# Hybrid encoder block on eight cores: two xT buffers and the next group's projections spread over other stages

## The chip, the cores and the metric

The kernel runs on the 8 cores of one Trainium2 chip. Each core computes one batch element of 4096 tokens on its own; the cores exchange nothing. The metric is the device time in microseconds (us) of the slowest core. Below, PE is TensorE, DVE VectorE, ACT ScalarE, POOL GpSimd and SP the queue that starts most transfers.

## The reference

```
proj = x @ w_in                      # x: 4096 x 1024 per core
conv_a, conv_b, q, k, v, qi, ki, wi, g_conv, g_attn = split(proj)
conv_out = silu(layer_norm(causal_conv31(conv_a * sigmoid(conv_b)))) @ w_conv_out
iscore = sum_h relu(rope(qi_h) . rope(layer_norm(ki))) * wi_h    # 8 indexer heads of 64
idx    = top_256(iscore over keys of this chunk of 64 and earlier ones)
attn_out = softmax(q . k[idx]) v[idx] @ w_attn_out               # 8 heads of 64
merged = sigmoid(g_conv + b0) * conv_out + sigmoid(g_attn + b1) * attn_out
x = layer_norm(alpha * x + merged @ w_out)
x = layer_norm(alpha * x + square(relu(x @ w_ff_in)) @ w_ff_out)  # 1024 -> 4096 -> 1024
```

## The kernel before

A core walks over 16 groups `g` of 256 tokens, each of two sub-blocks `s` of 128 rows. The keys, values and index keys of all earlier groups stay in SBUF, so that the score and attention stages grow with `g`. All weights stream in every group: 40 chunks of 1 MB, cast to bf16 once at the start into `wscr`, are loaded by SP into three slots `wslot` in the order of the list `order`; `next_chunk` asks for the chunk two places ahead, and SP waits in its own queue until a slot's last reader is done. For one group the stages are:

- `P_a`: 16 transposes of x into `xT`, the rotated indexer queries `qiT` (chunks 6 and 7, eight blocks of eight matmuls, multiplied by DVE into `s4a` and `rtmp`, added by POOL), and for each `s` the weights `wsc` and the normalised, rotated index key, put into `kiT`.
- `P_b`: conv inputs `u`, `qT`, the keys `KT`, and the values `Vp`; 26 yields, seven chunks.
- `indexer_a(s)`: eight heads for each 512 keys; a matmul into `pX`, ReLU by ACT into one of two `relu_t`, and a weighted sum into `iscore` by DVE. One yield for each head.
- `bisect(s)`: the top-256 threshold by 22 iterations; in each DVE counts one part of `iscore` against `t_mid` and ACT the other part by Sign, both writing `junk`, then three tiny DVE operations give the next `t_mid`.
- `indexer_b(s)`: the mask, transposed into `big16`. `attention(s)`: one yield for each 128 keys, of 18 matmuls and two exponentials of 128x512 (`PT`); then `attention_tail(s)`.
- `conv_taps`: four blocks of 31 matmuls, and `conv_ln`.
- `M_step`: eight merge blocks (24 matmuls, two sigmoids, two multiplications and a POOL addition through the one `s4a`), the output projection and the first LayerNorm, LN1, which ends on POOL.
- `F_step`: transposes of x, 32 F blocks (eight matmuls, ReLU by ACT into `rtmp`, square by POOL into `big16`), 128 matmuls of 512 columns into `pO`, and the second LayerNorm, LN2; 53 yields.

Every engine executes its instructions in the order in which the Python code emits them. What lies beside what is therefore decided by the generators: `interleave_until(ga, gb, na, nb)` emits `na` yields of the first and `nb` of the second in turn until the first ends, and `run` then emits what is left of the second. A helper records each operation, so that nearly all instructions have line 130 (transfers 153). Dependencies are kept per tile: a reader of any part of `s4a` or `xg` waits for the last writer of any part. The order of a period before, from the end of the second attention of group `g` on, is: `M_step(g)`, `P_a(g+1)`, `indexer_a(0)` and `bisect(0)` of `g+1` with `F_step(g)` and then `P_b(g+1)` as filler; the rest of the filler; `indexer_b(0)`; `indexer_a(1)` and `bisect(1)` with `attention(0)` and `conv_taps` as filler; `attention_tail(0)`, `conv_ln`, `indexer_b(1)`, and `attention(1)` alone.

Of the kernel before, what the change touches and what calls it, by code (L numbers as in the profile page):

```python
# [279 lines left out]
def build_program(L, topk):  # L280
# [20 lines left out]
    with ExitStack() as st:  # L301
# [194 lines left out]
        def P_a(g):  # L496
            xt = xg[g % 2]
            t0 = g * G
            transposes_to(xt, xT.t, xT)
            run(rope_proj(g, 6, qiT, lambda j: qiT.t[:, j, :]))  # L500
            wch = next_chunk(9)
            for s in range(NSUB):
                p = nextpx()
# [17 lines left out]
                fw.op("vector", lambda h, s=s: h.tensor_tensor(kB.t[:, 0:32], kn.t[:, 32:64], ropeTg.t[:, s, 64:96], op=ALU.mult),  # L521
                      reads=[kn, ropeTg], writes=[kB])
                fw.op("vector", lambda h, s=s: h.tensor_tensor(kB.t[:, 32:64], kn.t[:, 0:32], ropeTg.t[:, s, 96:128], op=ALU.mult),
                      reads=[kn, ropeTg], writes=[kB])
                fw.op("vector", lambda h: h.tensor_tensor(kr2.t[:, 0:64], kA.t[:, :], kB.t[:, :], op=ALU.add), reads=[kA, kB], writes=[kr2])
                fw.op("vector", lambda h: h.tensor_tensor(kr2.t[:, 64:128], kA.t[:, :], kB.t[:, :], op=ALU.add), reads=[kA, kB], writes=[kr2])
# [415 lines left out]
```

How the kernel before makes its waits and increments, by code:

```python
        def thunk(h, waits=waits, eng=eng, mname=mname, margs=margs, mkw=mkw):  # L127
            for e2, s in waits:
                h.wait_ge(e2.sem, s)
            getattr(h, mname)(*margs, **mkw).then_inc(eng.sem, 1)
# [19 lines left out]
        def thunk(h, waits=waits, pe=pe, o_ap=o_ap, i_ap=i_ap):  # L150
            for e2, s in waits:
                h.wait_ge(e2.sem, s)
            h.dma_start(out=o_ap, in_=i_ap).then_inc(pe.sem, 16)
# [12 lines left out]
                def body(h):  # L166
                    for th in eng.ops:
                        th(h)
                    if name == "sync":
                        for pe, s in final_waits:
                            h.wait_ge(pe.sem, s)
```

## Time and profile before

| | |
|---|---|
| median of 3 runs | 6794.8 us (6751.8 to 6819.3) |
| profiled execution | 6802.4 us, span of its slowest core 6800.9 us |
| PE matmuls busy | 3916.3 us (58%) |
| PE weight loads busy | 2427.7 us (36%) |
| DVE busy | 2991.2 us (44%) |
| ACT busy | 2844.3 us (42%) |
| POOL busy | 1035.5 us (15%) |
| mean rate of the DMA engines | 117 GB/s |
| ACT table loads | 113, 1.28 us each |
| granted TensorE clock, mean of the core | 0.743 |

### The profile page before, as it was taken

The page shows a single profiled execution, that of the slowest core. Times are in us where ns is not written, and L with a number is a line of the kernel's source. Part 1 is how long each engine was busy: PE and PEld are TensorE (multiplying, and loading weights), DVE is VectorE, ACT ScalarE, POOL GpSimd, SP SyncE. Part 2 cuts the span into 40 slices and gives each one's busy share as a digit, 9 for nine tenths or more (in the row PEclk, how much of TensorE's full clock was granted, in tenths as well). Part 3 has the DMA queues.
Part 4 walks back from the last instruction along what each step waited for, and adds up shares of the span by engine and source line. Part 5 has one row for each costly group of instructions (what it writes and reads, how often), then busy time and mean ns, then how long its engine had stood idle before and what let it go on. Part 6 is the DMA issues. An engine that isn't in the chain of part 4 may idle for free.

```text
span 6800.9 us, 95253 instructions; the slowest of 8 cores (6735.5 to 6800.9 us)
## 1 busy us (share of the span) xinstructions
PE 3916.3 (58%) x28432; PEld 2427.7 (36%) x28432; DVE 2991.2 (44%) x6429; ACT 2844.3 (42%) x5097; POOL 1035.5 (15%) x1167
## 2 busy tenths in 40 slices
PE   0147565757565647656565665655646646656656
PEld 0134343434333434333333433333324324334333
DVE  0013333434344544435455364653763654645641
ACT  0012223232434344444545445454564564564562
POOL 1002121212020212012020210201202102102102
PEclk9667776767676867777786876877868768668668
DMA  9974443525242423324132231422402303303304
GB/s 122 132 148 158 148 167 109 185 90 182 87 157 75 174 96 137 139 87 158 68 144 96 102 142 58 153 96 87 158 32 106 139 32 125 120 32 131 112 26 155
DMA packets 117033, 792.79 MB, mean 117 GB/s; under 512 B 12464, under 2 KB 21040, under 8 KB 29232
## 3 DMA queue, kind: packets, MB, share of 16 engines
q1 hardware_dynamic: 110256, 727.98, 30.2%
q0 software_dynamic: 6272, 58.72, 6.0%
q8 instruction: 238, 3.90, 0.2%
q14 instruction: 267, 2.19, 0.1%
HBM read 811.82 MB, written 58.72 MB: 128 GB/s over the span
## 4 chain that ended last, share of the span: by engine, by line
PE 39%; ACT 16%; DVE 15%; issue 9%; POOL 7%; DMA 6%; another core or an unknown queue 5%; DVEq 1%; ACTq 1%; POOLq 0%; SPq 0%
PE ps_pX L130 29%; PE ps_pO L130 10%; DMA sb_wslot<-wscr 6%; ACT sb_junk L130 5%; DVE sb_iscore L130 4%; POOL sb_xg L130 3%; ACT sb_relu_t L130 3%; POOL sb_big L130 2%; DVE sb_small L130 2%; ACT sb_rtmp L130 2%; ACT sb_PT L130 2%; DVE sb_stats L130 1%; POOL sb_acc L130 1%; ACT L130 1%
## 5 line engine op out<-in xcount | busy, mean ns | idle before, releaser
L130 PE MATMUL ps_pX<-sb_xT,sb_wslot 128*128 128x256 bf16 x6144 | 851.0, 306 | 896.0 <-DMA sb_wslot<-wscr 505.4
L130 ACT ACTIVATE sb_junk<-sb_iscore,sb_t_mid 128x208 uint8<-128x208 f32 (+29 forms) x660 | 860.5, 1304 | 689.5 <-DVE sb_t_mid L130 689.5
L130 PEld LDWEIGHTS ps_pX<-sb_xT,sb_wslot 128*128 128x128 bf16 x6144 | 660.1, 109 | 1074.3 <-issue 934.0
L130 DVE TENSOR_SCALAR_CACHE_REDUCE sb_junk<-sb_iscore,sb_t_mid 128x176 uint8<-128x176 f32 (+29 forms) x660 | 848.4, 1285 | 78.8 <-DVE sb_t_mid L130 3.1
L130 DVE SCALAR_TENSOR_TENSOR sb_iscore<-sb_relu_t,sb_wsc,sb_iscore 128x512 f32<-128x512 f32 (+2 forms) x1008 | 734.4, 729 | 334.1 <-ACT sb_relu_t L130 238.1
L130 ACT ACTIVATE sb_relu_t<-ps_pX 128x512 f32<-128x512 f32 (+3 forms) x1152 | 629.6, 562 | 270.0 <-DVE sb_iscore L130 162.2
L130 PE MATMUL ps_pX<-sb_s4a,sb_wslot 128*128 128x256 bf16 x4096 | 577.5, 295 | 213.9 <-ACT sb_rtmp L130 119.9
L130 ACT ACTIVATE sb_PT<-ps_pX 128x512 bf16<-128x512 f32 x1056 | 565.9, 603 | 148.5 <-PE ps_pX L130 142.0
L130 PE MATMUL ps_pO<-sb_wslot,sb_big 128*128 128x512 bf16 x2048 | 507.7, 416 | 112.5 <-POOL sb_big L130 112.5
L130 PEld LDWEIGHTS ps_pX<-sb_s4a,sb_wslot 128*128 128x128 bf16 x4096 | 401.4, 104 | 401.6 <-issue 333.8
L130 POOL TENSOR_TENSOR sb_big<-sb_rtmp 128x256 bf16<-128x256 f32 x512 | 362.4, 708 | 911.8 <-ACT sb_rtmp L130 614.3
L130 PE MATMUL ps_pX<-sb_big,sb_identB 128*128 128x512 bf16 x1056 | 427.3, 497 | 42.7 <-ACT sb_big L130 42.4
L130 POOL TENSOR_TENSOR sb_xg<-sb_xg,sb_lnbc 128x1024 f32<-128x1024 f32 x128 | 299.6, 2341 | 966.7 <-DVE sb_xg L130 957.5
L130 PE MATMUL ps_pX<-sb_qT,sb_KT 64*128 64x128 bf16 x4224 | 296.2, 260 | 206.2 <-ACT sb_relu_t L130 204.9
L130 ACT ACTIVATE sb_small_ln<-sb_small_ln,sb_epsT 128x1 f32<-128x1 f32 x96 | 28.3, 294 | 882.2 <-DVE sb_small_ln L130 882.0
L130 PEld LDWEIGHTS ps_pO<-sb_Vp,sb_PT 128*128 128x128 bf16 x4224 | 254.5, 113 | 379.9 <-issue 335.6
L130 PE MATMUL ps_pO<-sb_Vp,sb_PT 128*128 128x65 bf16 x4224 | 304.0, 215 | 140.2 <-ACT sb_PT L130 137.8
L130 PE MATMUL ps_pTb<-sb_identB,sb_attn 128*128 128x128 bf16 x128 | 16.5, 272 | 619.8 <-DVE sb_attn L130 619.8
L130 POOL TENSOR_TENSOR sb_acc<-sb_acc,sb_cmean 128x256 f32<-128x256 f32 x64 | 49.2, 768 | 2075.1 <-ACT sb_cmean L130 2012.4
L130 PEld LDWEIGHTS ps_pO<-sb_wslot,sb_big 128*128 128x128 bf16 x2048 | 213.8, 105 | 402.9 <-issue 257.4
L130 PE MATMUL ps_pX<-sb_kiT,sb_qiT 64*128 64x512 bf16 (+3 forms) x1152 | 302.3, 482 | 71.7 <-ACT sb_PT L130 35.4
L130 ACT ACT_TABLE_LOAD x113 | 145.0, 1283 | 370.1 <-DVE sb_small_ln L130 221.1
(91 smaller groups left out, 4342.7 us busy)
## 6 DMA issues: line engine op xcount, KB each, us to landing
sb_wslot<-wscr SPq DMA_DIRECT2D x640, 1024.0 KB, 5.9
wscr<-wall POOLq DMA_DIRECT2D x40, 1024.0 KB, 206.5
sb_lnbc<-lnbc SPq DMA_DIRECT2D x32, 1024.0 KB, 6.2
sb_xg<-x SPq DMA_DIRECT2D x16, 1024.0 KB, 8.0
out<-sb_xg POOLq DMA_DIRECT2D x16, 1024.0 KB, 13.9
sb_ropeFg<-ropeF SPq DMA_DIRECT2D x16, 256.0 KB, 3.8
sb_ropeTg<-ropeT SPq DMA_DIRECT2D x16, 128.0 KB, 3.5
sb_cvec<-cvec SPq DMA_DIRECT2D x1, 87.0 KB, 1.9
```

The source lines that it names most:

```text
L130: getattr(h, mname)(*margs, **mkw).then_inc(eng.sem, 1)
```

## The change

`xT` becomes two buffers, taken by the parity of the group. `P_a` becomes a generator, and `M_step` and `P_a` get yields. `P_a(g+1)` is now emitted as the last filler of `indexer_a(1)` and `bisect(1)` of group `g`, behind `attention(0)` and `conv_taps`. `attention(1)`, its tail, `M_step(g)`, `F_step(g)` and `P_b(g+1)` form one chain of filler for `indexer_a(0)` and `bisect(0)` of group `g+1`. The load of the next x and the order of the weight chunks follow. To make room for the second `xT`, the tile `kB` goes (its two halves are written into `kr2`, which is then added in place) and `small` shrinks from 64 to 16 columns.

```diff
-        xT = fw.sb("xT", [128, 8, G], BF16)
+        xTs = [fw.sb("xT%d" % i, [128, 8, G], BF16) for i in range(2)]
...
-        order = PA_ORDER + PB_ORDER + list(range(36, 40))
+        order = PA_ORDER + PB_ORDER
         for gg in range(NG):
-            order += list(range(10, 20))
+            order += list(range(36, 40))
             if gg + 1 < NG:
                 order += PA_ORDER
-            order += list(range(20, 36))
+            order += list(range(10, 20)) + list(range(20, 36))
             if gg + 1 < NG:
-                order += PB_ORDER + list(range(36, 40))
+                order += PB_ORDER
...
         def P_a(g):
             xt = xg[g % 2]
             t0 = g * G
-            transposes_to(xt, xT.t, xT)
-            run(rope_proj(g, 6, qiT, lambda j: qiT.t[:, j, :]))
+            xTg = xTs[g % 2]
+            transposes_to(xt, xTg.t, xTg)
+            yield
+            for _ in rope_proj(g, 6, qiT, lambda j: qiT.t[:, j, :]):
+                yield
...
+        load_x(0)
+        load_tabs(0)
+        load_ln(0)
+        run(P_a(0))
+        fns = CIA(0)
+        filler = P_b(0)
+        interleave_until(fns["indexer_a"](0), filler, na=3, nb=1)
+        interleave_until(fns["bisect"](0), filler, na=1, nb=2)
+        run(filler)
+        for g in range(NG):
+            last = (g + 1 == NG)
+            if not last:
+                load_x(g + 1)
             fns["indexer_b"](0)
-            filler = chain(fns["attention"](0), fns["conv_taps"]())
+            parts = [fns["attention"](0), fns["conv_taps"]()]
+            if not last:
+                parts.append(P_a(g + 1))
+            filler = chain(*parts)
             interleave_until(fns["indexer_a"](1), filler, na=4, nb=1)
             interleave_until(fns["bisect"](1), filler, na=1, nb=2)
             run(filler)
             fns["attention_tail"](0)
             fns["conv_ln"]()
             fns["indexer_b"](1)
-            run(fns["attention"](1))
-            fns["attention_tail"](1)
...
-            M_step(g)
-            if g + 1 < NG:
-                P_a(g + 1)
+            parts = [fns["attention"](1), gen_call(fns["attention_tail"], 1), M_step(g), F_step(g)]
+            if not last:
+                parts.append(P_b(g + 1))
+            filler = chain(*parts)
+            if not last:
                 fns = CIA(g + 1)
-                CIA_first(g + 1, fns, chain(F_step(g), P_b(g + 1)))
-                CIA_rest(g + 1, fns)
-            else:
-                run(F_step(g))
+                interleave_until(fns["indexer_a"](0), filler, na=3, nb=1)
+                interleave_until(fns["bisect"](0), filler, na=1, nb=2)
+            run(filler)
```

The first place is the queue of ACT at the end of `bisect(0)` of group 14, the group whose Sign has 2000 columns. The rows of before run from the last iterations of the loop to the first mask copy of `indexer_b(0)`; `sb_rtmp` is the ReLU of an F block, `sb_small_ln` a square root of a LayerNorm, `sb_s4a<-ps_pX` a sigmoid of P_b, `sb_Vp` a copy of V.

```order
L130 ACTIVATE sb_rtmp<-ps_pX 128x256 x2
L130 ACTIVATE sb_junk,sb_t_sg<-sb_iscore,sb_t_mid 128x2000 x10
L130 ACTIVATE sb_small_ln<-sb_small_ln,sb_epsT 128x1 x2
L130 ACTIVATE sb_junk,sb_t_sg<-sb_iscore,sb_t_mid 128x2000
L130 ACTIVATE sb_s4a<-ps_pX 128x256 x2
L130 ACTIVATE sb_junk,sb_t_sg<-sb_iscore,sb_t_mid 128x2000
L130 ACTIVATE sb_s4a<-ps_pX 128x256 x2
L130 ACTIVATE sb_junk,sb_t_sg<-sb_iscore,sb_t_mid 128x2000 x4
L130 CAST sb_Vp<-ps_pX 128x8x64 x2
L130 COPY sb_big<-ps_pTb 128x1024 x3
```

The same loop in the changed kernel, from its last merge block on (`sb_s4a<-ps_pX,sb_cvec` is a sigmoid of M_step, `CAST sb_s4a` the copy of F_step's transposes); nine rows of Sign and ReLU like the two shown stand where the middle is left out of this piece.

```order
L130 ACTIVATE sb_s4a<-ps_pX,sb_cvec 128x256 x4
L130 ACTIVATE sb_junk,sb_t_sg<-sb_iscore,sb_t_mid 128x2000 x3
L130 ACTIVATE sb_small_ln<-sb_small_ln,sb_epsT 128x1 x2
L130 ACTIVATE sb_junk,sb_t_sg<-sb_iscore,sb_t_mid 128x2000
L130 CAST sb_s4a<-ps_pX 128x4x128 x4
L130 ACTIVATE sb_rtmp<-ps_pX 128x256
L130 ACTIVATE sb_junk,sb_t_sg<-sb_iscore,sb_t_mid 128x2000
L130 ACTIVATE sb_rtmp<-ps_pX 128x256 x2
```

```order
L130 ACTIVATE sb_junk,sb_t_sg<-sb_iscore,sb_t_mid 128x2000
L130 ACTIVATE sb_rtmp<-ps_pX 128x256 x13
L130 ACTIVATE sb_small_ln<-sb_small_ln,sb_epsT 128x1 x2
L130 ACTIVATE sb_s4a<-ps_pX 128x256 x4
L130 CAST sb_Vp<-ps_pX 128x8x64 x2
```

Before, the last F block lies ten iterations ahead of LN2 and half of P_b lies inside the loop; now 11 F blocks (13 less the two of the last iteration), the second half of F_step, LN2 and all of P_b stand behind the last Sign, and M_step, LN1 and the transposes stand inside the loop.

The second place is the queue of ACT in `indexer_a(0)` of group 14: the first cycles, before.

```order
L130 ACTIVATE sb_relu_t<-ps_pX 128x512 x3
L130 CAST sb_s4a<-ps_pX 128x4x128 x4
L130 ACTIVATE sb_relu_t<-ps_pX 128x512 x3
L130 ACTIVATE sb_rtmp<-ps_pX 128x256
L130 ACTIVATE sb_relu_t<-ps_pX 128x512 x3
```

And in the changed kernel (`sb_PT` are the exponentials of the second attention of group 13).

```order
L130 ACTIVATE sb_relu_t<-ps_pX 128x512 x3
L130 ACTIVATE sb_PT<-ps_pX 128x512 x4
L130 ACTIVATE sb_relu_t<-ps_pX 128x512 x3
L130 ACTIVATE sb_PT<-ps_pX 128x512 x2
L130 ACTIVATE sb_relu_t<-ps_pX 128x512 x3
```

Where one ReLU of 256 columns stood between three indexer heads, two exponentials of 512 columns stand now.

## Rows read from the trace of the kernel before

**Rows 1.** Profile page, part 1: busy us, share of the span, instructions
```profile
PE 3916.3 (58%) x28432; PEld 2427.7 (36%) x28432; DVE 2991.2 (44%) x6429; ACT 2844.3 (42%) x5097; POOL 1035.5 (15%) x1167
```
**Rows 2.** By stretch: length, busy of PE, PEld, DVE, ACT, POOL (count), clock, DMA, GB/s
```profile
5592.00:5632.00 40.00, 37.04 (x497) 22.27 (x496) 1.22 (x4) 30.88 (x57) 0.00 (x0) 0.88 0.01 2
5632.00:5682.00 50.00, 32.35 (x235) 23.49 (x233) 13.72 (x28) 10.59 (x20) 10.45 (x10) 0.88 0.52 189
5682.00:5709.00 27.00, 11.26 (x85) 8.30 (x85) 9.39 (x34) 3.58 (x10) 7.58 (x6) 0.69 0.49 195
5709.00:5766.00 57.00, 43.66 (x243) 23.39 (x243) 45.67 (x64) 42.47 (x88) 17.73 (x20) 0.83 0.22 75
...
5776.00:5865.00 89.00, 55.79 (x299) 32.25 (x300) 68.81 (x131) 51.37 (x63) 17.78 (x18) 0.76 0.46 168
5865.00:5879.00 14.00, 12.55 (x98) 9.05 (x97) 6.18 (x15) 1.17 (x2) 5.82 (x8) 1.00 0.78 288
5886.00:5966.00 80.00, 52.85 (x353) 21.84 (x350) 43.48 (x64) 53.10 (x98) 0.00 (x0) 0.50 0.00 1
```
**Rows 3.** The same table: two whole transitions, `indexer_a(1)` of group 8, end stages
```profile
800.00:1029.00 229.00, 159.54 (x1013) 102.87 (x1012) 76.32 (x233) 57.60 (x143) 54.37 (x62) 0.79 0.50 177
2946.00:3199.00 253.00, 170.62 (x1254) 110.06 (x1252) 119.35 (x257) 98.39 (x191) 56.97 (x62) 0.84 0.44 158
3203.00:3250.00 47.00, 31.52 (x210) 12.91 (x207) 26.02 (x39) 32.70 (x62) 0.00 (x0) 0.50 0.02 8
6704.00:6745.00 41.00, 30.68 (x252) 22.93 (x250) 0.00 (x0) 12.26 (x32) 18.98 (x31) 0.97 0.64 222
6745.00:6776.00 31.00, 29.62 (x128) 12.84 (x128) 2.36 (x4) 0.00 (x0) 0.61 (x1) 0.92 0.45 170
5827.00:5879.00 52.00, 29.78 (x212) 22.09 (x211) 33.90 (x67) 18.04 (x23) 16.25 (x14) 0.77 0.51 188
```
**Rows 4.** Order of time, ACT in `indexer_a(1)` of group 14: start, us, instructions, idle
```profile
5895.57 0.60 ACT L130 ACTIVATE sb_relu_t<-ps_pX 128x512 f32<-128x512 f32 x1 [0.53 <-DVE sb_iscore L130]
...
5896.42 0.60 ACT L130 ACTIVATE sb_relu_t<-ps_pX 128x512 f32<-128x512 f32 x1 [0.26 <-DVE sb_iscore L130]
```
**Rows 5.** Order of time, DVE: successive counts, `bisect(0)` and `bisect(1)` of group 14
```profile
5779.01 2.00 DVE L130 TENSOR_SCALAR_CACHE_REDUCE sb_junk<-sb_iscore,sb_t_mid 128x1712 uint8<-128x1712 f32 x1
...
5782.51 2.00 DVE L130 TENSOR_SCALAR_CACHE_REDUCE sb_junk<-sb_iscore,sb_t_mid 128x1712 uint8<-128x1712 f32 x1
...
5802.86 2.00 DVE L130 TENSOR_SCALAR_CACHE_REDUCE sb_junk<-sb_iscore,sb_t_mid 128x1712 uint8<-128x1712 f32 x1
...
5805.92 2.00 DVE L130 TENSOR_SCALAR_CACHE_REDUCE sb_junk<-sb_iscore,sb_t_mid 128x1712 uint8<-128x1712 f32 x1
...
5827.84 1.99 DVE L130 TENSOR_SCALAR_CACHE_REDUCE sb_junk<-sb_iscore,sb_t_mid 128x1712 uint8<-128x1712 f32 x1
...
5842.48 1.99 DVE L130 TENSOR_SCALAR_CACHE_REDUCE sb_junk<-sb_iscore,sb_t_mid 128x1712 uint8<-128x1712 f32 x1
...
5983.20 2.05 DVE L130 TENSOR_SCALAR_CACHE_REDUCE sb_junk<-sb_iscore,sb_t_mid 128x1760 uint8<-128x1760 f32 x1
...
5987.18 2.05 DVE L130 TENSOR_SCALAR_CACHE_REDUCE sb_junk<-sb_iscore,sb_t_mid 128x1760 uint8<-128x1760 f32 x1
```
**Rows 6.** Order of time, merge blocks of group 13: ACT, DVE, next ACT
```profile
5644.66 1.04 ACT L130 ACTIVATE sb_s4a<-ps_pX,sb_cvec 128x256 f32<-128x256 f32 x2 [2.08 <-POOL sb_mergedT L130]
...
5645.81 0.95 DVE L130 TENSOR_TENSOR sb_s4a<-ps_pX,sb_s4a 128x256 f32<-128x256 f32 x2 [2.16 <-PE ps_pX L130]
...
5647.78 1.04 ACT L130 ACTIVATE sb_s4a<-ps_pX,sb_cvec 128x256 f32<-128x256 f32 x2 [2.08 <-PE ps_pX L130]
```
**Rows 7.** Order of time, LN1 of group 13 and `P_a` of group 14
```profile
5682.05 2.58 ACT L130 CAST sb_xT<-ps_pX 128x512 bf16<-128x512 f32 x4
...
5683.82 4.83 POOL L130 TENSOR_TENSOR sb_xg<-sb_xg,sb_lnbc 128x1024 f32<-128x1024 f32 x2 [3.98 <-DVE sb_xg L130]
...
5702.70 0.45 PE L130 MATMUL ps_pX<-sb_identF,sb_kr 128*128 128x128 f32 x1 [4.28 <-DVE sb_kr L130]
```

More of the change, by code:

```diff
@@ L338, in build_program @@
         kA = fw.sb("kA", [128, 64], F32)
-        kB = fw.sb("kB", [128, 64], F32)
         kr2 = fw.sb("kr2", [128, 128], F32)
         wsc = fw.sb("wsc", [128, NSUB, 8], F32)
-        small = fw.sb("small", [128, 64], F32)
+        small = fw.sb("small", [128, 16], F32)
         steps = fw.sb("steps", [128, nb], F32)
@@ L520, in P_a @@
                       reads=[kn, ropeTg], writes=[kA])
[L521 to L526, printed above, removed]
+                fw.op("vector", lambda h, s=s: h.tensor_tensor(kr2.t[:, 64:96], kn.t[:, 32:64], ropeTg.t[:, s, 64:96], op=ALU.mult),
+                      reads=[kn, ropeTg], writes=[kr2])
+                fw.op("vector", lambda h, s=s: h.tensor_tensor(kr2.t[:, 96:128], kn.t[:, 0:32], ropeTg.t[:, s, 96:128], op=ALU.mult),
+                      reads=[kn, ropeTg], writes=[kr2])
+                fw.op("vector", lambda h: h.tensor_tensor(kr2.t[:, 0:64], kA.t[:, :], kr2.t[:, 64:128], op=ALU.add), reads=[kA, kr2], writes=[kr2])
+                fw.op("vector", lambda h: h.tensor_tensor(kr2.t[:, 64:128], kA.t[:, :], kr2.t[:, 64:128], op=ALU.add), reads=[kA, kr2], writes=[kr2])
                 p2 = nextpx()
@@ L534, in P_b @@
             t0 = g * G
+            xTg = xTs[g % 2]
             wch = next_chunk(0)
@@ L559, in P_b @@
                     fw.op("tensor", lambda h, p=p, kc=kc, s=s, wch=wch: h.matmul(
-                        p.t[:, 0:512], xT.t[:, kc, s * 128:(s + 1) * 128], wch.t[:, kc * 512:(kc + 1) * 512],
-                        start=(kc == 0), stop=(kc == 7)), reads=[xT, wch], writes=[p])
+                        p.t[:, 0:512], xTg.t[:, kc, s * 128:(s + 1) * 128], wch.t[:, kc * 512:(kc + 1) * 512],
+                        start=(kc == 0), stop=(kc == 7)), reads=[xTg, wch], writes=[p])
                 kt = g * NSUB + s
@@ L768, in M_step @@
             xt = xg[g % 2]
+            xTg = xTs[g % 2]
             for j in range(8):
@@ L875, in interleave_until, with gen_call @@
                         break
-        def CIA_first(g, fns, filler):
-            interleave_until(fns["indexer_a"](0), filler, na=3, nb=1)
-            interleave_until(fns["bisect"](0), filler, na=1, nb=2)
-            run(filler)
-        def CIA_rest(g, fns):
+        def gen_call(fn, *args):
+            fn(*args)
+            yield
+        assert NSUB == 2
+        load_x(0)
[11 more added lines that the diff above has]
+                load_x(g + 1)
             fns["indexer_b"](0)
-            filler = chain(fns["attention"](0), fns["conv_taps"]())
+            parts = [fns["attention"](0), fns["conv_taps"]()]
+            if not last:
+                parts.append(P_a(g + 1))
+            filler = chain(*parts)
             interleave_until(fns["indexer_a"](1), filler, na=4, nb=1)
```

32 lines of the change are left out of this document (13 added, 19 removed).

## The prediction

> **What bounds the kernel now.** I first read the stage table of one whole group transition, from the second attention of group 13 to the last V projection of group 14 [rows 2], because the page's engine shares average over stages with different limits: no engine is busy for much more than half of the span [rows 1]. The reader should see three kinds of stage in it. In the first three rows (40, 50 and 27 us: second attention, merge with the first LayerNorm, P_a) nothing runs beside the stage; DVE is busy for 1 us in 40, then 14 in 50, then 9 in 27. In the next (57 us, `indexer_a(0)`) and in the one from 5776 (89 us, `bisect(0)`) the DVE is busy 80 and 77 per cent, and here F_step and half of P_b of the other group are hidden. Then only 14 us of P_b stand alone. Transitions 1 to 2 and 7 to 8 take 229 and 253 us as a whole [rows 3], 13 to 14 the 287 us that [rows 2] cover.
>
> A bisection iteration is a chain DVE count, ACT sign, three tiny DVE operations. Successive starts of the count show its price by what is interleaved [rows 5]: 3.06 us with only TensorE work beside it, 3.50 with two F blocks, 3.98 with two attention steps (0.87 above the 3.11 that a bare one with that count of 2.05 would take), 14.64 with the two LayerNorm halves. Since ACT and DVE take their queues in order, all that a filler gives ACT or DVE lengthens the chain; what it gives TensorE alone is free. So the best filler is one heavy on TensorE and light on ACT and DVE. That is the second half of F_step, 128 wide matmuls which alone take 31 us [rows 3] with 4 additions on DVE.
>
> **The change, part by part.** The yields that the two loops of a transition offer are unchanged: one for three indexer yields (21 at 13 to 14), then two in each of 22 iterations. Before they took 53 yields of F_step and 12 of P_b. Now 28 yields of second attention, 1 tail and 14 of M_step come first, so 65 - 43 = 22 are left: the transposes and 21 of 32 F blocks. All else of F_step and all of P_b stand alone behind the bisection, as the order of ACT shows.
>
> *Removed* at 13 to 14: the 40, 50 and 27 us as stages of their own, and the old lengths of the two loops and the rest, 287 us in all. P_a comes back in `bisect(1)`, which had 13 iterations to spare.
>
> *indexer_a(0) beside the second attention.* No such stage exists before; the nearest is `indexer_a(1)` beside the first attention: 80 us for 16 cycles of four indexer heads and one attention step, 5.0 us each [rows 2]. The next head's ReLU follows after 0.85 us [rows 4], so with three heads a cycle is 5.0 - 0.87 = 4.1 us, and 64 / 3 = 21.3 cycles are 87 us, against 57 with F blocks as filler. For 7 to 8 the row is 47 us for 10 cycles [rows 3]: 4.7 - 0.87 = 3.83, times 13.3 = 51 us. For 1 to 2 I take the same 3.83, times 5.3 = 20 us. Lower bound at 13 to 14: ACT's own work, 64 ReLUs of 0.60 and 42 exponentials of 0.54, 61 us; upper bound: the two apart, 57 + 21 x 1.3 = 84, and 5 for alternation, 89. I take the value near the upper one, since its neighbour stage ran with the granted clock at 0.50, which is 1.2 GHz throughout, while F filler had 0.83 and the attention alone 0.88 [rows 2].
>
> The Trainium skill (Perfetto Trace Analysis, Optimization Strategy) says that regimes with different most-contended engines may gain from being interleaved. By that rule this stage would fall to the ACT bound. The rows here speak against it: `indexer_a(1)` is exactly such an interleaving, and ACT is busy in only 53 of its 80 us.
>
> *bisect(0) at 13 to 14*, 22 iterations: 3.5 with two attention steps at 3.95 = 14; tail and the Sigmoid table 4.6 (an estimate: 40 us less 28 steps of 1.3 leaves 3.6, and one for the table); 4 with two merge blocks each. A block alone takes 3.12 us, sigmoid to sigmoid through DVE and POOL, because s4a is one buffer [rows 6]; in an iteration the count (2.00) and 1.06 of small steps come first, then one round of 3.12 and one more pair of multiplications, 0.95: 7.1 a pair, 28 us. Two iterations with the output projection 11.5 (an estimate: the 50 us row less 25 for eight blocks and 11.5 for LayerNorm leaves 13). LayerNorm 14.6, from LN2's row. Then one new wait: F_step's transposes read what POOL writes last in LN1 (4.8 us), followed by four ACT casts and the first F block; ACT takes them ahead of the next sign. Before, P_a and the first indexer heads stood between and hid this. 5.1 + 3.6 + 1.7 = 10.4 for that iteration [rows 7]; least 3.1, if it is hidden. Last, 10 iterations of two F blocks at 3.5 = 35. Sum 118, against 89.
>
> *Alone behind it*: 11 F blocks of 41 / 32 = 1.28 us, 14; the second half of F_step 31 [rows 3]; LN2 and P_b. From the end of F_step's matmuls to the last V projection the old trace needs 52 us beside the bisection [rows 3]; the next weight chunks wait in SP's queue behind the LayerNorm table load, which waits for POOL, and that stays. I take 50. Sum 95, against 14.
>
> *P_a in bisect(1)*: ACT casts 2.6 less the 1 us of DVE steps they cover, 1.7; eight rope multiplications, each half of the 0.95 that two of the same size take [rows 6], with a POOL wait in each pair of the second half, 5; two chains for the index key, 4.3 us for which TensorE waits for the key and about 0.9 for its transpose and ACT's cast, with one table load of 1.28, 11.7 [rows 7]. Together 18, where 27 stood; least 9, the DVE work alone [rows 2], most 27. Its weight chunks and x are requested early enough: SP's x load now stands ahead of the conv chunks and the previous output store left long before.
>
> Sum for 13 to 14: 87 + 1.5 for the first steps + 10 for the maximum and minimum + 118 + 95 + 18 = 330, that is +43 us.
> For 7 to 8 the count shrinks to 2.00 x 2176 / 3712 = 1.17 and a bare iteration to 2.3: 51 + 1.5 + 7 + 105 (1.5 attention pairs at 3.2, 4.6, 25.4, 11.5, 14.2, 10.4, 12 F pairs at 2.8) + 90 + 18 = 272, +19.
> For 1 to 2: 20 + 1.5 + 4 + 101 (no attention left; 13.5 F pairs at the 2.6 that F blocks need anyway) + 86 + 18 = 231, +2.
> The mean of the three, 21 us, times 15 transitions is +320 us. The profiled execution took 6802.4 us, 8 above the median 6794.8; I put the difference on the median: **7115 us**, 1.047 times.
>
> The double buffer of xT itself, the in-place kr2 and the smaller `small` cost nothing: the operation counts are the same. The first projections, the last group's merge and F_step are as before.
>
> **The rivals.**
> *Overlap as meant (ends faster).* The place is `indexer_a(0)` beside the attention: if the clock stays at 2.4 GHz there it falls to 64 us, P_a to 9, the transposes' wait away (-7), merge pairs to 6.2 (-4). At 13 to 14 that is 23 + 9 + 7 + 4 = 43 us less, no change; at smaller groups the cycles scale, a mean of 14 + 9 + 7 + 4 = 34 against +21: -13 x 15 = -195, 6600 us. It decides when the mean gain passes 21 us. For it: ACT and DVE have idle time in every stage; against: the same mix ran at 0.50. Chance 0.07. The skill's rule above belongs here.
> *The moved work cancels.* Only the clock and P_a turn out well, 14 + 9 = 23 against 21: -2 x 15 = -30, 6765 us, within 1 per cent. Chance 0.08.
> *TensorE at 1.2 GHz in the merge too.* 24 matmuls of 256 columns, 2.6 us a block at the clock of 1.00 (192 in 21.6 us for eight, PE's share of the second row), become 5.3, a pair 10.6: +14 at each transition; with P_a at 27, +23 x 15 = +345 on the sum, 7460 us. For it: the stage follows one at 0.50; against: dense matmuls brought the clock back within each stage of [rows 2]. Chance 0.07. [...]
> *The forecast*, slower by 1 to 7 per cent: chance 0.78.
>
> **How the numbers follow.** A change of about 1 per cent, 68 us, is what a measurement of this kernel can tell from none. Slower by more: 0.78 + 0.07 = 0.85; within: 0.08; faster: 0.07. Range: down by 1.0 us on each of about 190 cycles at half the chance (-95) and P_a at 13 (-75), 6945; up by P_a at 23 (+75) and a third of the clock rival's merge cost (+70), 7260.
>
> **What would show it.** In the profile after: `indexer_a(0)` beside the attention near 85 us at group 14 with a clock near 0.5 to 0.6; merge iterations of about 7 us; one of 10 behind LayerNorm's 14.6; after the last count about 95 us with ACT under a third busy; `bisect(1)` longer by 18; the loss growing with the group, near zero at the first ones. Wrong would be: a cycle near 3 us, an even loss over the groups (then a wait I have not seen), or a tail far under 90 because P_b's matmuls run early.

## The result and the profile after

The changed kernel takes 7190.1 us (median of 9 executions, 7141.5 to 7261.1) against 6805.1 us (10 executions, 6751.8 to 6860.6) for the kernel before on the same chip: a ratio of 1.058, with a 95% interval of 1.052 to 1.064. Forecast were 7115 us in a range of 6945 to 7260; the sign and the range hold, and the loss is 385 us where 320 were worked out. Medians are over all executions, while ratios and intervals leave out those in which one die ran longer at a lower clock, so that a ratio can differ from that of the medians by one per cent. The profiled execution of the changed kernel took 7141.5 us, the lowest of the nine, so what its trace can account for is the difference to the profile before, 339 us; the other 46 us are spread between executions.

The page's first part, to be read against [rows 1]:

```profile
PE 3970.7 (56%) x28432; PEld 2459.2 (34%) x28432; DVE 2968.2 (42%) x6429; ACT 2830.0 (40%) x5097; POOL 986.9 (14%) x1167
```

The counts are the same and so nearly is the busy time: no work was added, and 339 us of idle time were. The stage table of the changed kernel on core 3 (length, busy us of PE, PEld, DVE, ACT, POOL, granted clock, DMA share, GB/s) for transition 13 to 14: the whole from the first exponential of the second attention to the last V projection, `indexer_a(0)` beside the second attention, `bisect(0)`, what stands alone behind it, `indexer_a(1)`, and `bisect(1)` with P_a of group 15.

```profile
5854.00:6167.00 313.00, 200.46 (x1388) 119.91 (x1387) 141.87 (x246) 133.12 (x228) 51.09 (x58) 0.74 0.33 117
5849.00:5942.00 93.00, 63.65 (x457) 28.51 (x456) 42.68 (x64) 58.18 (x110) 0.00 (x0) 0.54 0.00 1
5952.00:6072.00 120.00, 70.26 (x524) 49.91 (x524) 73.85 (x140) 68.09 (x99) 26.80 (x31) 0.81 0.39 141
6073.00:6167.00 94.00, 66.39 (x405) 41.02 (x406) 17.59 (x37) 8.98 (x21) 24.28 (x27) 0.85 0.60 208
6174.00:6254.00 80.00, 52.54 (x351) 21.84 (x350) 43.62 (x64) 52.95 (x98) 0.00 (x0) 0.50 0.02 7
6264.00:6360.00 96.00, 40.63 (x418) 30.24 (x418) 63.34 (x138) 62.82 (x80) 2.90 (x4) 0.73 0.21 77
```

The whole is 313 us, where the same stretch took 287 before. Against [rows 2], `indexer_a(0)` took 57 us with F blocks at a clock of 0.83 and now takes 93 at 0.54; its DVE work is the same (45.67 and 42.68 us). `bisect(0)` grew from 89 to 120. Behind it stand 94 us in which ACT works for 9, where 14 us stood. Only `indexer_a(1)`, which the change leaves alone, is the same 80 us at 0.50.

The spacing of DVE's counts in `bisect(0)` of group 14, changed kernel, in order of time (start, us): an attention pair, the attention tail, the first and the fourth pair of merge blocks, the LayerNorm, and the two iterations behind it. [rows 5] have the like of before.

```profile
5958.61 2.00 DVE L130 TENSOR_SCALAR_CACHE_REDUCE sb_junk<-sb_iscore,sb_t_mid 128x1712 uint8<-128x1712 f32 x1
5962.58 2.00 DVE L130 TENSOR_SCALAR_CACHE_REDUCE sb_junk<-sb_iscore,sb_t_mid 128x1712 uint8<-128x1712 f32 x1
5967.70 1.99 DVE L130 TENSOR_SCALAR_CACHE_REDUCE sb_junk<-sb_iscore,sb_t_mid 128x1712 uint8<-128x1712 f32 x1
5978.38 1.99 DVE L130 TENSOR_SCALAR_CACHE_REDUCE sb_junk<-sb_iscore,sb_t_mid 128x1712 uint8<-128x1712 f32 x1
...
5992.47 1.99 DVE L130 TENSOR_SCALAR_CACHE_REDUCE sb_junk<-sb_iscore,sb_t_mid 128x1712 uint8<-128x1712 f32 x1
5999.34 1.99 DVE L130 TENSOR_SCALAR_CACHE_REDUCE sb_junk<-sb_iscore,sb_t_mid 128x1712 uint8<-128x1712 f32 x1
...
6010.86 1.99 DVE L130 TENSOR_SCALAR_CACHE_REDUCE sb_junk<-sb_iscore,sb_t_mid 128x1712 uint8<-128x1712 f32 x1
6026.77 1.99 DVE L130 TENSOR_SCALAR_CACHE_REDUCE sb_junk<-sb_iscore,sb_t_mid 128x1712 uint8<-128x1712 f32 x1
6031.97 2.00 DVE L130 TENSOR_SCALAR_CACHE_REDUCE sb_junk<-sb_iscore,sb_t_mid 128x1712 uint8<-128x1712 f32 x1
6042.22 2.00 DVE L130 TENSOR_SCALAR_CACHE_REDUCE sb_junk<-sb_iscore,sb_t_mid 128x1712 uint8<-128x1712 f32 x1
```

The differences are 3.97 for attention steps, 5.1 for the tail, 10.7 for the first merge pair, 6.9 for the fourth, 15.9 for LN1, then 5.2 and 10.3.

### The profile page after: what moved, and what is told of

It reads as the page before. It is cut to its first block, busy times and chain, and to the rows that moved or that the text cites. A ratio compares the mean times of both kernels' runs of the same rounds, so it can differ in the third digit from the quotient of the medians.

```text
span 7139.9 us, 94274 instructions; the slowest of 8 cores (7123.7 to 7139.9 us)
## 1 busy us (share of the span) xinstructions
PE 3970.7 (56%) x28432; PEld 2459.2 (34%) x28432; DVE 2968.2 (42%) x6429; ACT 2830.0 (40%) x5097; POOL 986.9 (14%) x1167
## 3 DMA queue, kind: packets, MB, share of 16 engines
q14 instruction: 263, 2.15, 0.1%
## 4 chain that ended last, share of the span: by engine, by line
PE 40%; ACT 16%; DVE 15%; issue 9%; POOL 8%; DMA 5%; another core or an unknown queue 5%; DVEq 1%; ACTq 1%; POOLq 0%; SPq 0%
PE ps_pX L130 30%; PE ps_pO L130 9%; DMA sb_wslot<-wscr 5%; ACT sb_junk L130 4%; ACT sb_relu_t L130 4%; POOL sb_big L130 3%; DVE sb_iscore L130 3%; POOL sb_xg L130 3%; ACT sb_PT L130 3%; DVE sb_small L130 2%; ACT sb_rtmp L130 2%; DVE sb_junk L130 2%; DVE sb_stats L130 1%; POOL sb_acc L130 1%
## 5 line engine op out<-in xcount | busy, mean ns | idle before, releaser
L130 PE MATMUL ps_pX<-sb_xT,sb_wslot 128*128 128x256 bf16 x6144 | 810.8, 297 | 716.6 <-DMA sb_wslot<-wscr 540.7
L130 PE MATMUL ps_pX<-sb_qT,sb_KT 64*128 64x128 bf16 x4224 | 362.3, 284 | 438.8 <-ACT sb_relu_t L130 437.0
L130 PE MATMUL ps_pX<-sb_s4a,sb_wslot 128*128 128x256 bf16 x4096 | 523.0, 279 | 142.9 <-ACT sb_rtmp L130 125.7
L130 PE MATMUL ps_pX<-sb_big,sb_identB 128*128 128x512 bf16 x1056 | 496.2, 569 | 0.8 <-ACT sb_big L130 0.8
L130 PEld LDWEIGHTS ps_pO<-sb_Vp,sb_PT 128*128 128x128 bf16 x4224 | 294.6, 126 | 491.2 <-issue 476.3
L130 PEld LDWEIGHTS ps_pX<-sb_qT,sb_KT 64*128 64x128 bf16 x4224 | 202.6, 117 | 702.7 <-issue 687.0
L130 PE MATMUL ps_pX<-sb_kiT,sb_qiT 64*128 64x512 bf16 (+3 forms) x1152 | 344.4, 549 | 86.0 <-ACT sb_PT L130 83.0
L130 POOL TENSOR_TENSOR sb_big<-sb_rtmp 128x256 bf16<-128x256 f32 x512 | 313.7, 613 | 512.2 <-ACT sb_rtmp L130 397.1
L130 DVE SCALAR_TENSOR_TENSOR sb_t_t<-sb_t_cd,sb_t_sg 128x1 f32<-128x1 f32 x660 | 125.9, 191 | 565.2 <-ACT sb_junk L130 534.5
L130 ACT ACTIVATE sb_rtmp<-ps_pX 128x256 f32<-128x256 f32 x512 | 195.3, 381 | 340.1 <-PE ps_pX L130 182.9
```

The source lines that it names most:

```text
L130: getattr(h, mname)(*margs, **mkw).then_inc(eng.sem, 1)
```

## The experiments

Two explanations of the long `indexer_a(0)` stood against each other. By the first TensorE's clock, 1.2 GHz in most of this mix, sets the pace. By the second the five PSUM buffers `pX` do: the indexer's heads take the five in turn, the attention's scores take pX0 with pX1 and pX2 with pX3 alternately out of the same five, and so each waits for ACT to release what the other filled. A third question was how much of the loss is not in this stage at all, but comes from what the attention pushes out of the loops.

### Which part of the change loses

**Only P_a moved.** The second attention, its tail and M_step stand alone again.

```diff
-            parts = [fns["attention"](1), gen_call(fns["attention_tail"], 1), M_step(g), F_step(g)]
+            run(fns["attention"](1))
+            fns["attention_tail"](1)
+            run(M_step(g))
+            parts = [F_step(g)]
```

> The changed kernel with attention(1), its tail and M_step run alone again, so that of the change only the second xT and P_a inside bisect(1) are left; filler of indexer_a(0) and bisect(0) is F_step, then P_b, as before. Order-of-filler theory: bisect(1) longer by 18 us at each transition, 25 us gone between the merge and indexer_a(0), 3 us of new wait at F_step's transposes: about -4 us x 15, 6745 us, within 1 per cent of before. Rival, P_a inside bisect(1) is what costs (its chains block the bisection): most of the loss stays, 7000 us or more.

Measured 6729.8 us, ratio 0.992 (0.988 to 0.996). This half of the change wins a little: the transitions get 18 to 28 us shorter and `bisect(1)` 16 to 19 longer.

**P_a alone.** The changed kernel, with `P_a(g + 1)` run by itself behind `attention_tail(0)`, `conv_ln` and `indexer_b(1)`.

```diff
-            if not last:
-                parts.append(P_a(g + 1))
...
+            if not last:
+                run(P_a(g + 1))
```

> The changed kernel with P_a run alone behind indexer_b(1) instead of inside bisect(1); the long chain of filler stays. Order-of-filler theory: bisect(1) shorter by 18 us, P_a alone 27 us: +9 x 15 = +135 us on the changed kernel, 7325 us. Rival, P_a inside bisect(1) is what costs: this falls back to near before, 6850 us or less.

Measured 7295.5 us, ratio 1.075 (1.065 to 1.085): `bisect(1)` shrinks by 18 us and P_a alone takes 27, so that its place in the bisection is worth 9 us in each group, as the first run said.

**Second attention and tail alone**, M_step still filler.

```diff
-            parts = [fns["attention"](1), gen_call(fns["attention_tail"], 1), M_step(g), F_step(g)]
+            run(fns["attention"](1))
+            fns["attention_tail"](1)
+            parts = [M_step(g), F_step(g)]
```

> The changed kernel with attention(1) and its tail run alone again; the filler is M_step, F_step, P_b. Order-of-filler theory: attention 40 us alone at the large groups, but indexer_a(0) falls from 92 to about 80 and all F blocks and most of F_step's second half come back into bisect(0), so what stands alone behind it falls from 95 to about 55-60: 280 us for transition 13 to 14 against 287 before, 218 against 229 at the small ones, about -9 x 15: 6670 us. Rival, moving M_step and the wait behind LN1 into the loops is what costs: the larger part of the loss stays, about 7000 us.

Measured 6638.5 us, ratio 0.977 (0.966 to 0.988). By the two ratios this edit is worth about 550 us against the changed kernel: all of the loss, and more. The other parts together (P_a in `bisect(1)`, M_step beside the indexer) make the kernel 2.3% faster. The same stages as above, on core 4 of this kernel: second attention alone, `indexer_a(0)` with merge blocks, `bisect(0)`, alone behind it.

```profile
5455.00:5494.00 39.00, 36.29 (x500) 21.04 (x496) 1.22 (x4) 31.36 (x58) 0.00 (x0) 0.92 0.01 2
5494.00:5580.00 86.00, 55.23 (x361) 33.31 (x362) 66.75 (x94) 47.84 (x95) 22.80 (x18) 0.82 0.41 147
5590.00:5666.00 76.00, 52.31 (x285) 28.57 (x289) 59.94 (x111) 52.09 (x70) 15.95 (x26) 0.88 0.50 169
5666.00:5716.00 50.00, 32.07 (x224) 23.53 (x223) 15.81 (x35) 4.58 (x9) 16.55 (x14) 0.80 0.57 207
```

The attention costs 39 us by itself; taken out, it gives back 7 in `indexer_a(0)`, 44 in `bisect(0)` and 44 behind it.

**More filler in the loop.** Four yields for each iteration of `bisect(0)` in place of two, so that less is left behind it.

```diff
-                interleave_until(fns["bisect"](0), filler, na=1, nb=2)
+                interleave_until(fns["bisect"](0), filler, na=1, nb=4)
```

> The changed kernel with four instead of two filler yields in each iteration of bisect(0) of the groups from 1 on. Order-of-filler theory: the iterations that merge and F blocks stretch stay bound by them, but F_step's second half comes into the loop; nothing gained at small groups, 25 us at the large ones, mean 12: -180 us on the changed kernel, 7010 us. Rival, a low TensorE clock or P_a is what costs: same as the changed kernel within 1 per cent.

Measured 7108.9 us, ratio 1.047 (1.039 to 1.054), and so about 80 us of the 180 expected, between the two expectations. On core 1, `bisect(0)` and the rest behind it:

```profile
5936.00:6128.00 192.00, 118.93 (x804) 77.09 (x805) 83.80 (x160) 77.70 (x120) 45.18 (x50) 0.84 0.47 168
6128.00:6144.00 16.00, 15.77 (x131) 12.10 (x128) 7.29 (x19) 1.10 (x2) 6.10 (x8) 1.00 0.84 283
```

208 us against 215: the 94 us behind the loop went nearly whole into it. The work behind the loop does not lose by its place; the loop has hardly any room for it. That each filler step that gives ACT or DVE something stretches the chain of the iteration, as [rows 5] show for single ones, is the likely reason; this run doesn't take the steps apart.

### Clock or shared PSUM buffers

**The stages apart.** As the third run, and `indexer_a(0)` without any filler.

```diff
-                interleave_until(fns["indexer_a"](0), filler, na=3, nb=1)
+                run(fns["indexer_a"](0))
```

> As e3 (attention(1) alone), and indexer_a(0) of the groups from 1 on alone as well, without any filler; M_step, F_step and P_b fill bisect(0) only. Theory that attention beside the indexer hides nothing: indexer_a(0) of group 14 takes about 52 us, attention(1) 40, together no more than the 92 us that they take interleaved (with only 21 of 28 attention steps), and bisect(0) has room for 7 more yields: about -5 us a transition on the changed kernel, 7115 us. Rival, the interleaving did fill idle time and only the displaced filler costs: at least +15 us a transition, 7400 us.

Measured 7087.6 us, ratio 1.035 (1.021 to 1.050). The attention and the indexer of group 14 on core 7, each alone:

```profile
5756.00:5795.00 39.00, 36.03 (x497) 21.10 (x495) 1.22 (x4) 31.08 (x58) 0.00 (x0) 0.92 0.01 2
5795.00:5846.00 51.00, 33.58 (x70) 7.10 (x68) 42.42 (x63) 35.59 (x65) 0.00 (x0) 0.51 0.00 1
```

The 39 us are those of 28 attention steps, while the 93 us of the changed kernel hold only 21 of them. The same work apart is 51 + 39 x 21 / 28 = 80 us, and it is 93 when interleaved: in the changed kernel the two do not overlap at all, and lose 13 us besides, though PE, DVE and ACT are busy 64, 43 and 58 us of the 93. By the ratios the kernel with the two apart is 2.3% faster than the changed kernel, 1.035 against 1.058.

**Why**, in order of time, on core 3 of the changed kernel: two cycles of that stage (start, us, in brackets the idle time before and what ended it).

```profile
5878.55 1.09 ACT L130 ACTIVATE sb_relu_t<-ps_pX 128x512 f32<-128x512 f32 x2 [0.93 <-PE ps_pX L130]
...
5879.78 0.26 PE L130 MATMUL ps_pX<-sb_qT,sb_KT 64*128 64x128 bf16 x1 [1.01 <-ACT sb_relu_t L130]
5880.17 0.60 ACT L130 ACTIVATE sb_relu_t<-ps_pX 128x512 f32<-128x512 f32 x1 [0.53 <-DVE sb_iscore L130]
...
5880.91 0.58 PE L130 MATMUL ps_pX<-sb_qT,sb_KT 64*128 64x128 bf16 x7 [0.86 <-ACT sb_relu_t L130]
...
5882.13 1.08 ACT L130 ACTIVATE sb_PT<-ps_pX 128x512 bf16<-128x512 f32 x2 [1.36 <-PE ps_pX L130]
5882.25 0.65 PE L130 MATMUL ps_pO<-sb_Vp,sb_PT 128*128 128x65 bf16 x8
...
5882.83 1.03 PE L130 MATMUL ps_pX<-sb_kiT,sb_qiT 64*128 64x512 bf16 x3
5883.64 1.08 ACT L130 ACTIVATE sb_relu_t<-ps_pX 128x512 f32<-128x512 f32 x2 [0.43 <-PE ps_pX L130]
...
5884.87 0.26 PE L130 MATMUL ps_pX<-sb_qT,sb_KT 64*128 64x128 bf16 x1 [1.01 <-ACT sb_relu_t L130]
```

The reader should follow one ring. The score matmuls (`sb_qT,sb_KT`) wait for the ReLUs of heads whose results lie in the buffers that the scores want; the exponential waits for the scores; TensorE's queue then has the next three heads; and ACT's next ReLU waits for these. The ring takes 5.09 us (5879.78 to 5884.87). Cycles in which the rotation of five happens to give other buffers are shorter, and the mean is 92.4 / 21.3 = 4.3 us.

The rotation can be seen in the lengths. A cycle takes three of five buffers in turn and one of two pairs, so that the same buffers meet again after ten cycles. From 5859.23 on the cycles, from the matmuls of one set of three heads to the next, take 3.7, 3.6, 5.6, 5.6, 5.1, 5.1, 4.0, 4.0, 3.5 and 3.5 us, and then 3.7, 3.4, 5.4, 5.6, 4.8, 5.5 and 4.0, while the granted clock is 0.50 in all of them but the three from 5902.78 to 5915.27. So the length follows the place in the rotation far more than the clock. The second cycle of either round has the same place and the same instructions; the first ran at 0.50, the other at full clock:

```profile
5862.89:5866.52 3.63, 2.93 (x22) 1.41 (x22) 2.34 (x4) 2.66 (x6) 0.00 (x0) 0.50 0.01 2
5906.44:5909.86 3.42, 1.78 (x21) 0.96 (x22) 2.08 (x4) 2.66 (x6) 0.00 (x0) 1.00 0.00 0
```

Twice the clock takes 0.21 us off the cycle, on all eight cores, where the place in the rotation makes up to 2.15 us.

**The buffers divided.** Attention always takes `pX0` and `pX1`, every other use rotates over the other three.

```diff
-            p = pX[pxi[0] % NPX]
+            p = pX[2 + pxi[0] % 3]
...
-                    banks = [pX[2 * (kt % 2)], pX[2 * (kt % 2) + 1]]
+                    banks = [pX[0], pX[1]]
```

> The changed kernel with the five pX banks of PSUM divided: attention takes pX0 and pX1 alone, every other stage rotates over the other three. Theory of shared banks (the score matmuls of attention wait until ACT has read the ReLU input that the indexer left in the same banks, so ReLUs, scores, exponentials and the next indexer matmuls stand in a row): a cycle of indexer_a(0) falls from 4.3 to about 3.4 us, one of indexer_a(1) from 5.0 to 4.2: 189 x 0.9 + 152 x 0.8 = -290 us, 6900 us. Rival, the 1.2 GHz clock alone makes the cycle long: no change within 1 per cent, or slower for want of banks.

Measured 6981.6 us, where 6900 were expected, ratio 1.027 (1.020 to 1.035): half of the loss is gone. `indexer_a(0)`, `indexer_a(1)` and `bisect(1)` of group 14 on core 1:

```profile
5707.00:5775.00 68.00, 52.74 (x453) 25.75 (x450) 42.58 (x63) 55.09 (x110) 0.00 (x0) 0.76 0.01 2
6014.00:6078.00 64.00, 50.77 (x353) 25.21 (x354) 43.38 (x63) 51.01 (x98) 0.00 (x0) 0.55 0.01 3
6088.00:6194.00 106.00, 51.36 (x428) 35.08 (x428) 63.85 (x139) 63.90 (x80) 2.90 (x4) 0.64 0.20 70
```

The first stage falls from 93 to 68 us, the second from 80 to 64, with the same instructions. The third grows from 96 to 106: attention pairs in a bisection take 5.5 us in place of 4.0, since the attention has lost its second pair of buffers. A cycle of the first stage now, in order of time:

```profile
5733.07 0.21 PE L130 MATMUL ps_pX<-sb_qT,sb_KT 64*128 64x128 bf16 x1
5733.28 1.11 ACT L130 ACTIVATE sb_relu_t<-ps_pX 128x512 f32<-128x512 f32 x2
...
5733.56 0.38 PE L130 MATMUL ps_pX<-sb_qT,sb_KT 64*128 64x128 bf16 x7 [0.28 <-ACT sb_PT L130]
...
5736.15 0.21 PE L130 MATMUL ps_pX<-sb_qT,sb_KT 64*128 64x128 bf16 x1
```

3.08 us, and the scores wait 0.28 us for an exponential and no longer for a ReLU. Here the cycles are alike at both levels of the clock; two of them, as stretches:

```profile
5747.90:5750.98 3.08, 2.08 (x22) 1.01 (x22) 2.25 (x4) 2.55 (x6) 0.00 (x0) 1.00 0.00 0
5756.96:5760.04 3.08, 2.95 (x23) 1.41 (x22) 2.25 (x4) 2.55 (x7) 0.00 (x0) 0.50 0.00 0
```

In both ACT is busy 2.55 us of the 3.08. The Trainium skill (Perfetto Trace Analysis, Matmuls) asks that independent matmul groups rotate through different banks. Both streams did rotate before, and this run shows that it also matters who shares the buffers.

**The clock, by itself.** Each indexer matmul is issued twice (the same result into the same buffer), so that TensorE idles less.

```diff
+                        for _rep in range(2):
+                            fw.op("tensor", lambda h, p=p, hd=hd, r0=r0, c=c, wc=wc: h.matmul(
```

> The changed kernel with each indexer matmul issued twice in a row into the same bank, with the same result. Clock theory: the added TensorE work lifts the granted clock of indexer_a from 0.5 towards 1.0, everything else of TensorE in the cycle halves: 0.5 us less a cycle on 341 cycles, -170 us, 7020 us. Theory of a serial chain at a clock that stays at 1.2 GHz: up to 0.43 us more for each head that is in the chain, about one in each cycle exposed: +0.4 to +0.9 us a cycle, 7330 to 7500 us.

Measured 7247.2 us, ratio 1.063 (1.049 to 1.076). `indexer_a(0)` and `indexer_a(1)` on core 2:

```profile
5895.00:5992.00 97.00, 72.18 (x513) 31.65 (x511) 42.58 (x63) 57.28 (x109) 0.00 (x0) 0.61 0.00 1
6226.00:6310.00 84.00, 57.35 (x414) 24.08 (x411) 43.80 (x64) 52.70 (x98) 0.00 (x0) 0.64 0.01 4
```

The clock rises from 0.54 and 0.50 to 0.61 and 0.64, not to 1, and both stages get 4 us longer. The price lies between the two expectations, and the run alone doesn't exclude that a full 2.4 GHz would help, since that state was not reached. The cycles at full clock above speak against it: they gain 0.21 us with the buffers shared, and nothing with the buffers divided. And with the buffers divided the clock of `indexer_a(1)` stays at 0.55 and the stage is 16 us shorter, which the clock can't have done.

**Divided only where it pays.** A flag divides the buffers while an indexer is emitted; elsewhere all have their rotation back. First the changed kernel:

```diff
-            p = pX[pxi[0] % NPX]
+            p = pX[2 + pxi[0] % 3] if split[0] else pX[pxi[0] % NPX]
...
-                    banks = [pX[2 * (kt % 2)], pX[2 * (kt % 2) + 1]]
+                    b0 = 0 if split[0] else 2 * (kt % 2)
+                    banks = held[kt] = [pX[b0], pX[b0 + 1]]
```

> The changed kernel with the matmul banks divided only while an indexer is emitted. e6_bank_split had the division everywhere and took 6982; its attention pairs in the bisections took 5.5 us in place of 4.0, about 105 us in all. If that is all it lost there: about 6880, still slower than before, since the merge and feed-forward pairs that attention(1) displaces still stand behind the bisection. Rival (the shared banks are the whole loss): 6810 or less, no slower than before.

Measured 6868.0 us, ratio 1.013 (1.004 to 1.022). On core 1, `indexer_a(0)`, `bisect(0)`, what is behind it, and `indexer_a(1)`:

```profile
5679.00:5747.00 68.00, 51.95 (x458) 25.41 (x454) 42.59 (x63) 55.03 (x110) 0.00 (x0) 0.78 0.01 2
5757.00:5877.00 120.00, 68.83 (x524) 48.94 (x524) 74.33 (x141) 68.94 (x101) 26.81 (x31) 0.84 0.39 141
5878.00:5973.00 95.00, 67.56 (x405) 40.98 (x402) 17.37 (x37) 9.46 (x22) 23.98 (x27) 0.86 0.61 209
5979.00:6044.00 65.00, 52.66 (x354) 25.74 (x354) 43.44 (x63) 51.89 (x99) 0.00 (x0) 0.53 0.02 8
```

The same for the kernel before, divided during `indexer_a(1)` alone:

> The kernel before with the matmul banks divided only while indexer_a(1) is emitted. If the indexer beside attention(0) is held by the shared banks in the kernel before as well (80 us at the last groups, cycle 5.0 to 4.0): 152 cycles by 1 us, about 150 us less, 6650. Rival (no bank is waited for there, or single-buffered attention costs as much): within 1% of before.

Measured 6651.4 us, ratio 0.984 (0.978 to 0.989), a gain of about 110 us by the ratio, somewhat less than expected. On core 4 `indexer_a(1)` of group 14:

```profile
5798.00:5862.00 64.00, 52.83 (x352) 25.93 (x352) 42.95 (x62) 51.03 (x97) 0.00 (x0) 0.50 0.00 1
```

64 us where [rows 2] have 80, at the same clock of 0.50. So the kernel before lost time to shared buffers as well. And here is the split of the loss. With the buffers shared the change costs 5.8%, about 390 us; with the buffers divided in both kernels it costs 3.0% by the two ratios, about 200 us, give or take 70 by their intervals. The difference, about 190 us, is the price of the shared buffers in `indexer_a(0)`, and the traces agree: the sum of this stage over the 16 groups is 197 us less (839 to 643). The other 200 us are what remains: `bisect(0)` at 120 and 95 us alone behind it are as long as before the division.

### A kernel that beats both

**Part of the projections into bisect(1).** As the third run, with P_b but for the queries emitted behind P_a (chunk order 0, 1, 4, 5, 8, then 2, 3).

```diff
-                parts.append(P_a(g + 1))
+                parts += [P_a(g + 1), P_b(g + 1, late=False)]
...
-                parts.append(P_b(g + 1))
+                parts.append(P_b(g + 1, early=False))
```

> As e3 (attention(1) alone, filler M_step, F_step, P_b), and all of P_b but the q projection moved behind P_a into bisect(1), which has up to 11 empty iterations; weight order to match. Order-of-filler theory: bisect(1) longer by about 10 us, the work that stands alone behind bisect(0) shorter by about 30: -20 x 15 on e3, 6340 us. Rival, the P_b work costs inside the bisection what it saves behind it: within 1 per cent of e3.

Measured 6497.9 us, ratio 0.951 (0.940 to 0.963); the gain on the third run is 2.6% by the ratios, about 175 us, where 300 were expected. At group 14 the time from the last count of `bisect(0)` to the first ReLU of `indexer_a(1)`, the mask of `indexer_b(0)` included, falls from 57 to 37 us and not to nothing, and `bisect(1)` pays 6 us for its new filler. The trace of this kernel has in the 37 us: 4.5 until F_step's last matmuls are done, LN2 from 5564.7 to 5581.6, in which POOL is busy for 9.7, then the last four query blocks, each with one DVE and one POOL operation, up to 5588.3, and the mask.

**With the buffers divided in `indexer_a(1)`.**

```diff
+            split[0] = True
             interleave_until(fns["indexer_a"](1), filler, na=4, nb=1)
+            split[0] = False
```

> e8_pb_split (attention(1) and tail alone, most of P_b in bisect(1)) with the matmul banks divided while indexer_a(1) is emitted: attention has pX0 and pX1, the rest the three others; elsewhere every tile is double-buffered again. If the shared banks set the indexer's pace beside attention(0), its cycle goes from 5.0 to about 4.0 us (e6: 80 us to 64 us in the last groups), 152 cycles: about 150 us less than e8_pb_split (6498), 6350. If single-buffered attention costs what is won, within 1% of e8_pb_split.

Measured 6354.9 us (4 executions, 6304.9 to 6477.7). The ratio, formed as above, is 0.933 (6305.8 against 6759.6 us) and rests on two executions, too few for an interval. That is 1.8% below the kernel without the division, about 120 us, where 150 were expected. The traces agree: `indexer_a(1)` of group 14 falls from 80 to 65 us, which is the expected cycle, and its sum over the 16 groups from 712 to 604, 108 us, since the smaller groups gain less. It is the fastest kernel of this study.

**Convolution first in the filler**, ahead of `attention(0)`.

```diff
-            parts = [fns["attention"](0), fns["conv_taps"]()]
+            parts = [fns["conv_taps"](), fns["attention"](0)]
```

> f1_banks_pb with the convolution's part of the filler ahead of attention(0), so that it runs beside indexer_a(1), and the attention pairs it displaces run in bisect(1). If the convolution, mostly TensorE work, is hidden better beside the indexer than behind it, some 11 us in each of 16 groups: about 180 us less than f1, 6170 to 6200. If the displaced attention pairs cost in bisect(1) what the convolution cost there, no change against f1 (within 1%).

Measured 6356.5 us, ratio 0.938 (0.933 to 0.944), and no gain: the executions behind the ratio, 6344.6 to 6360.6 us, lie 38 us or more above the two behind the ratio of the kernel with the attention first, less than 1%. On core 3, `indexer_a(1)` and `bisect(1)` of group 14, and then the same two on core 0 of the kernel that has the attention first:

```profile
5479.00:5551.00 72.00, 57.03 (x407) 31.73 (x405) 43.39 (x63) 49.70 (x95) 0.00 (x0) 0.71 0.26 91
5561.00:5658.00 97.00, 53.41 (x510) 36.57 (x510) 67.68 (x151) 69.54 (x92) 4.58 (x7) 0.82 0.22 78
```

```profile
5439.00:5504.00 65.00, 51.59 (x354) 25.16 (x352) 43.20 (x63) 51.60 (x98) 0.00 (x0) 0.55 0.12 46
5514.00:5618.00 104.00, 62.47 (x562) 45.78 (x562) 67.96 (x152) 67.59 (x88) 4.58 (x7) 0.83 0.32 113
```

169 us either way: the indexer stage pays 7 for the convolution and `bisect(1)` gives 7 back. Over all groups it gives back less: `indexer_a(1)` sums to 115 us more and `bisect(1)` to 83 less in the two traces. The clock went from 0.55 to 0.71 in the first stage and the stage got longer.

## Why the prediction was right, and where it was not

*The sum of transition 13 to 14.* Forecast +43 us, measured 287 to 313 in the transition and 18 more in `bisect(1)`: +44. At 7 to 8, +19 forecast and +24 measured (253 to 259, and 18); at 1 to 2, +2 forecast and -6 measured (229 to 206, and 16). The mean of the three is 20.7 us against 21.3 worked out, and the loss grows with the group as foretold. What the 320 us lacked of 339 comes of taking three transitions for fifteen: from one last V projection to the next the loss is -7 us at 1 to 2, 8 at 4 to 5, 26 at 7 to 8, 38 at 10 to 11, 44 at 13 to 14 and 50 at 14 to 15, 22.7 in the mean of the fifteen. Transition 0 to 1 costs nothing (-1): P_a stands alone there, 26 us, since group 0 has no `bisect(1)`, and the rest is 27 us shorter. The gap from 339 us to the medians is the spread named above.

*`indexer_a(0)` beside the attention*, 87 us: measured 92.4. The step took its cycle from `indexer_a(1)`, and that was the right neighbour for a reason which the prediction did not have. It put the neighbour's pace down to the granted clock; the divided buffers showed that 16 of the neighbour's 80 us and 25 of the 93 here are waits for shared `pX`, at a clock of 0.50 in the first case, and full clock took only 0.21 us off a cycle. That the number came close is in part luck: both stages happen to have the wait that the prediction did not name. The stated upper bound, the two stages apart, 84 to 89, was not a bound: apart the same work takes 80 us and interleaved 92.4.

*`bisect(0)`*, 118: measured 120.7. The terms inside were less good than their sum. Attention pairs 3.97 (3.95 forecast), later merge pairs 6.9 to 7.2 (7.1), the output projection 11.5 (11.5) and F pairs 3.5 (3.5) were right. The tail and the first merge pair took 5.1 and 10.7, 15.8 where 4.6 and 7.1 had been put: +4. LN1 took 15.9 for 14.6: +1. The step that failed is the new wait of F_step's transposes, put at one iteration of 5.1 + 3.6 + 1.7 = 10.4. It is two iterations, 5.2 and 10.3: +5. POOL's additions end at 6031.82, within the first iteration, where a DVE step beside them takes 2.11 us; that makes 5.2 of a bare 3.1. The transposes begin at 6032.08, just after the next count, and this second iteration also holds the Sign, which waits behind the casts and the first F block until 6038.95 and takes 2.1, and 1.1 us of small steps behind it; the sum had neither. The whole is off by only 3 us by luck, because two counts were too high: the attention iterations took 3.1, 3.8 and 4.0, 11 and not 14, and for the F pairs 28 us and the last count remained, and not 35.

*Alone behind it*, 95: measured 94.8, with ACT busy 9 us of 94 ("under a third"). *P_a in `bisect(1)`*, 18: measured 15 to 20 in groups 1 to 14, 17.6 in the mean.

*The rivals.* Overlap as meant asked for a clock of 2.4 GHz in the first stage and 64 us; it was 0.54 and 93. What brought the stage near its 64 us, to 68, was the division of the buffers and not the clock. The Trainium skill's rule on interleaved regimes (Perfetto Trace Analysis, Optimization Strategy) is borne out in part. It held for M_step and P_a (the kernel with both 0.977, that with P_a alone 0.992). It did not hold for the second attention as the change has it: interleaved 93 us for 80 apart. With the buffers divided it held for the stage, 68 us for 80, and still not for the kernel (1.013), since the attention pushes other filler out. TensorE at 1.2 GHz in the merge didn't come: the clock of `bisect(0)` is 0.81 and a merge pair takes 6.9. The 21.6 us for 192 matmuls that priced this rival are a row of the next merge, at a clock of 1.00, and not of the second row of [rows 2], whose clock is 0.88.

What stays open: how a whole stage of indexer and attention would run at a full clock, since only single cycles had one; and whether what is left behind `bisect(0)` once P_b is moved, the end of F_step, LN2 and the queries, can be hidden, which no run tried.

## What to carry to other kernels

Price a filler not by its length but by what it takes from the loop it is put into: every yield is a slot, and what a new filler pushes out must stand somewhere. Two streams that are emitted in turns and take their PSUM buffers out of the same set can wait for each other's evacuation and take longer than one after the other; give each its own buffers while they run together, and only then. If a stage runs at a low granted clock, compare it with another of the same clock before blaming the clock.
